# Mixer entry: earlier loads of three weight blocks, splits in another order, GpSimd without splits

### What is the reference?

```python
def rms_norm(x, g):
    y = x * lax.rsqrt(jnp.mean(x * x, axis=-1, keepdims=True) + RMS_EPS)
    return y * g

def swiglu(x, w1, w2):
    z = x @ w1
    return (jax.nn.silu(z[..., :FFN_HIDDEN]) * z[..., FFN_HIDDEN:]) @ w2      # @ w2: the down-projection

h = h + 0.5 * rms_norm(swiglu(rms_norm(h, ffn1_norm_pre), ffn1_w1, ffn1_w2), ffn1_norm_post)
u = rms_norm(h, mix_norm_pre)
z = u @ w_in                      # columns: attention q, k, v; mLSTM q, k, v, gates; merge gates
...
```

### What does the change do?

Three things. The five `w_raw` buffers trade places, so that blocks 1, 2 and 3 lie over ring buffers of the down-projection that are read for the last time some steps before its end; their loads wait for those reads (`down_split`) in place of the last read of all. The splits that GpSimd did for blocks 3, 5 and 8 go to VectorE. ScalarE and VectorE take splits and norms in another order, in which the splits follow the order in which TensorE uses the blocks.

```diff
--- before.py
+++ after.py
@@ -102,7 +102,7 @@
 WO_ORDER = ((0, 0), (0, 1), (1, 0), (1, 1), (2, 0), (3, 0), (2, 1), (3, 1))
 SPLIT = 4
 
-POOL_LO_NORM = (B_AQ + 3, B_KV + 1, B_MQ + 2)
+POOL_LO_NORM = ()
 POOL_LO_SIG = tuple(B_SIG + n for n in (0, 1, 2, 4)) + tuple(range(B_SIG + 5, B_UT + SPLIT, 2))
 POOL_LO_MERGE = ()
 POOL_LO = POOL_LO_NORM + POOL_LO_SIG + POOL_LO_MERGE
@@ -221,7 +221,7 @@
         junk = at("junk", 148, [P, 2, D], BF16)
         w_hi = at("w_hi", 152, [P, SPLIT, 1024], F32R)
         w_lo = at("w_lo", 168, [P, SPLIT, 1024], F32R)
-        w_raw = [at(f"w_raw{n}", 184 + 4 * n, [P, 1024]) for n in range(RAW)] + \
+        w_raw = [at(f"w_raw{n}", kb, [P, 1024]) for n, kb in enumerate((184, 192, 196, 200, 188))] + \
                 [at(f"w_raw{RAW + n}", kb, [P, 1024]) for n, kb in enumerate((108, 112, 116, 120, 124, 132, 140, 144))]
 
         ident = at("ident", 204, [P, P])
@@ -402,7 +402,7 @@
                 sp.wait_ge(*left_done(UNITS - 1, "P2"))
             elif b < RAW:
 
-                sp.wait_ge(f1_lo, ITEMS_ALL)
+                sp.wait_ge(*down_split(FREED[b - 1]) if b - 1 < len(FREED) else (f1_lo, ITEMS_ALL))
             src = stream[b]
             nk, n = src.shape[1], src.shape[2]
             sp.dma_start(w_raw[raw_slot(b)][:, 0:nk * n].rearrange("p (k n) -> p k n", k=nk), src
@@ -418,7 +418,7 @@
             slot = raw_slot(b)
             before = 0
             if slot:
-                before = len(DOWN_LOADS[slot - RAW if slot >= RAW else slot - 1 + NB::DOWN_RAW]) + (slot >= RAW)
+                before = len(DOWN_LOADS[slot - RAW if slot >= RAW else NB + slot % 4::DOWN_RAW]) + (slot >= RAW)
             return raw_loaded[slot], 16 * (before + len(raw_users(b)) + 1)
 
         def split_hi(act, b):
@@ -572,12 +572,21 @@
 
             return DOWN_LOADS.index((step, DOWN_QUARTERS[down_product(step)][0])) + n
 
+
+        FREED = (154, 155, 157)
+
+        def down_split(q):
+
+            step, _ = DOWN_LOADS[q]
+            assert down_product(step) == "P2"
+            return f1_lo, UNIT_ITEMS + 2 * step + q - down_load(step, 0) + 1
+
         def down_raw_of(q):
             return down_raw[q % DOWN_RAW][:, :]
 
         def down_in(q):
             n = q % DOWN_RAW
-            return raw_loaded[RAW + n if n < NB else n - NB + 1], 16 * (q // DOWN_RAW + (2 if n < NB else 1))
+            return raw_loaded[RAW + n if n < NB else (n - NB - 1) % 4 + 1], 16 * (q // DOWN_RAW + (2 if n < NB else 1))
 
         def down_sum_done(step):
             return f1_sum, len(SUMS) * UNITS + step - GROUPS + 1
@@ -1185,7 +1194,7 @@
         SQUARES = [(0, 0), (1, 0), (0, 1), (1, 1), (2, 0), (3, 0), (2, 1), (3, 1), (4, 0), (5, 0), (6, 0), (7, 0), (4, 1),
                    (5, 1), (6, 1), (7, 1)]
 
-        INVERSES = [(0, 0), (1, 0), (0, 1), (1, 1), (2, 0), (3, 0), (2, 1), (3, 1), (4, 0), (5, 0), (6, 0), (4, 1), (7, 0),
+        INVERSES = [(0, 0), (1, 0), (0, 1), (1, 1), (2, 0), (3, 0), (2, 1), (3, 1), (4, 0), (5, 0), (6, 0), (7, 0), (4, 1),
                     (5, 1), (6, 1), (7, 1)]
 
         def norm_col(kind, i, second):
@@ -1260,10 +1269,6 @@
 
                     pool.wait_ge(*step_done(STEPS - 1))
                     nc.gpsimd.memset(q_st[:, :, :, :], 0.0).then_inc(qst_zero, 1)
-                    for b in POOL_LO_NORM[:2]:
-                        split_lo_pool(pool, b)
-            for b in POOL_LO_NORM[2:]:
-                split_lo_pool(pool, b)
             pool.wait_ge(*consumed(B_MG - SPLIT))
             for w in (w_hi, w_lo):
                 nc.gpsimd.memset(w[:, B_MG % SPLIT, :].bitcast(F32), 0.0).then_inc(gate_zeroed, 1)
@@ -2581,20 +2586,20 @@
 
             splits = splitter(hi, act, 2)
 
-            splits(3)
+            splits(B_KV)
             square_root(act, 4, 0)
             square_root(act, 5, 0)
+            splits(B_KV + 1)
             square_root(act, 6, 0)
-            splits(B_KV)
             square_root(act, 7, 0)
-            splits(B_KV + 1)
+            splits(B_MQ)
+            queries_left(act)
+            splits(B_MQ + 1)
             square_root(act, 4, 1)
-            queries_left(act)
             square_root(act, 5, 1)
-            splits(B_MQ)
+            splits(B_MQ + 2)
             square_root(act, 6, 1)
             square_root(act, 7, 1)
-            splits(B_MQ + 1)
             keys_values_left(act)
             splits(B_MQ + 3)
             mix_keep(act, 4)
@@ -2694,16 +2699,19 @@
 
             splits = splitter(lo, dve, 2, POOL_LO)
 
-            splits(2)
+            dve.wait_ge(f1_lo, ITEMS_ALL)
+            splits(3)
             last_out()
+            splits(B_KV)
             post_norm(dve, 4)
             post_norm(dve, 5)
-            splits(B_KV)
+            splits(B_KV + 1)
             post_norm(dve, 6)
+            post_norm(dve, 7)
+            splits(B_MQ)
             pre_norm(dve, 4)
-            post_norm(dve, 7)
             pre_norm(dve, 5)
-            splits(B_MQ)
+            splits(B_MQ + 2)
             pre_norm(dve, 6)
             pre_norm(dve, 7)
             splits(B_MQ + 3)
```

### Where does the old version spend its time?

The page is one execution under the profiler, slowest core; times in us unless marked ns, Lnnn a source line. Parts: engine busy times, 40 slices in busy tenths (PEclk is TensorE's granted clock), DMA queues, the critical chain, the costliest instruction groups (busy, mean ns, idle before and its releaser), DMA issues.

```text
span 1101.0 us, 13528 instructions; the slowest of 8 cores (1085.0 to 1101.0 us)
## 1 busy us (share of the span) xinstructions
PE 1029.6 (94%) x4781; PEld 849.7 (77%) x4781; DVE 810.3 (74%) x1058; ACT 550.6 (50%) x851; POOL 234.8 (21%) x178
## 2 busy tenths in 40 slices
PE   4889999999999999999999999689989999879996
PEld 3668888888888888887888878588767788668875
DVE  5767667666776676676788796675977946999987
ACT  5543333333333333344444564544464746678875
POOL 2602212202220221220000030536243410230000
PEclk9899999999999999999999999889989999999999
DMA  8024233233423332589876644675145487989992
GB/s 229 4 67 124 77 112 118 98 86 106 134 67 115 115 112 79 169 219 299 249 251 192 211 160 153 175 208 185 45 115 159 147 287 195 314 300 317 307 341 102
DMA packets 128179, 185.63 MB, mean 169 GB/s; under 512 B 8842, under 2 KB 65216, under 8 KB 128112
## 3 DMA queue, kind: packets, MB, share of 16 engines
q1 hardware_dynamic: 119664, 154.50, 46.0%
q0 software_dynamic: 8448, 30.27, 8.5%
HBM read 159.83 MB, written 24.90 MB: 168 GB/s over the span
## 4 chain that ended last, share of the span: by engine, by line
PE 69%; DVE 17%; DMA 6%; issue 3%; ACT 3%; POOL 0%; SPq 0%; DVEq 0%; ACTq 0%; POOLq 0%
PE acc L449 22%; PE acc L451 22%; PE acc L450 21%; DVE w_lo L435 5%; DMA w_raw<-ffn_w 3%; DVE item_lo L851 2%; DVE keys L1541 2%; DMA down_raw<-ffn_w 2%; ACT w_hi L431 1%; DMA x_in<-x 1%; PE acc L1698 1%; PE acc L1692 1%; PE acc L2217 1%; DMA w_raw<-w_in 1%; PE acc L1297 1%
## 5 line engine op out<-in xcount | busy, mean ns | idle before, releaser
L435 DVE TENSOR_TENSOR w_lo<-w_raw,w_hi 128x1024 fp32r<-128x1024 f32 x131 | 177.7, 1379 | 43.4 <-ACT w_hi L431 40.8
L431 ACT ACTIVATE w_hi<-w_raw 128x1024 fp32r<-128x1024 f32 x150 | 156.9, 1058 | 68.4 <-PE acc L451 47.9
L449 PE MATMUL acc<-S_hi,item_hi 128*128 128x512 f32 x352 | 137.7, 391 | 0.2 <-DVE S_lo L668 0.2
L450 PE MATMUL acc<-S_lo,item_hi 128*128 128x512 f32 x352 | 137.4, 390 | 0.0
L451 PE MATMUL acc<-S_hi,item_lo 128*128 128x512 f32 x352 | 137.3, 390 | 0.0
L449 PE MATMUL acc<-item_hi 128*128 128x512 f32 x308 | 121.2, 394 | 3.3 <-DVE item_lo L851 3.3
L451 PE MATMUL acc<-item_hi,item_lo 128*128 128x512 f32 x308 | 120.6, 392 | 0.0
L450 PE MATMUL acc<-item_lo,item_hi 128*128 128x512 f32 x308 | 120.4, 391 | 0.0
L851 DVE TENSOR_TENSOR item_lo<-item_f,item_hi 128x512 fp32r<-128x512 f32 x88 | 75.9, 862 | 59.2 <-ACT item_hi L836 59.2
L449 PE MATMUL acc<-A_hi,item_hi 128*128 128x512 f32 x264 | 104.8, 397 | 5.2 <-ACT p_x L976 3.8
L851 DVE TENSOR_TENSOR item_lo<-down_raw,item_hi 128x512 fp32r<-128x512 f32 x110 | 86.5, 809 | 27.4 <-ACT item_hi L836 27.1
(11 more groups left out here) (362 smaller groups left out, 2144.7 us busy)
## 6 DMA issues: line engine op xcount, KB each, us to landing
w_raw<-ffn_w SPq DMA_DIRECT2D x66, 512.0 KB, 11.4
w_raw<-w_in SPq DMA_DIRECT2D x46, 512.0 KB, 5.6
quarter<-ffn_w SPq DMA_DIRECT2D x88, 256.0 KB, 4.0
down_raw<-ffn_w SPq DMA_DIRECT2D x88, 256.0 KB, 5.5
down_raw<-hid_dram SPq DMA_DIRECT2D x77, 256.0 KB, 4.7
hid_dram<-hid_sum POOLq DMA_DIRECT2D x11, 1024.0 KB, 5.8
hid_dram<-hid_f POOLq DMA_DIRECT2D x11, 512.0 KB, 3.2
x_in<-x SPq DMA_DIRECT2D x8, 512.0 KB, 10.9
```

What stands on the lines that cost most here:

```text
L431: nc.scalar.activation(w_hi[:, b % SPLIT, :], w_raw[raw_slot(b)][:, :], ACT.Copy).then_inc(whi_ready, 1)
L435: nc.vector.tensor_tensor(w_lo[:, b % SPLIT, :], w_raw[raw_slot(b)][:, :], w_hi[:, b % SPLIT, :].bitcast(F32), ALU.subtract).then_inc(wlo_ ...
L449: nc.tensor.matmul(acc, a_hi, b_hi, start=first, stop=False, skip_group_check=more)
L450: nc.tensor.matmul(acc, a_hi, b_lo, start=False, stop=False, skip_group_check=more)
```

### How long did it take before?

| what | value |
|---|---|
| time, median of 3 runs | 1097.58 us |
| profiled execution, its own time | 1102.83 us |
| its span (slowest core, core 2) | 1101.0 us |
| spans of the eight cores | 1085.0 to 1101.0 us |
| busy: PE, DVE, ACT, POOL | 94%, 74%, 50%, 21% of the span |
| PE busy and granted clock, slice 26 of 40 (688 to 716 us) | 6 and 8 tenths |
| PE busy and granted clock, slice 27 of 40 (716 to 743 us) | 8 and 8 tenths |
| at the entry, VectorE: split of one block; one norm scaling; the two last adds of the down-projection | 1.22 us; 1.28 us; 2.35 us |

### Faster or slower?

The kernel now needs 0.7% less time.

| | before | after |
|---|---|---|
| time, median of 18 runs each | 1099.49 us | 1092.59 us |
| ratio after to before, 95% interval | | 0.993 (0.9912 to 0.9948) |
| profiled execution, its own time; its span | 1102.83; 1101.0 us | 1096.11; 1094.2 us |
| entry stretch, mean of 8 cores (range) | 55.7 us (54.2 to 58.5) | 46.7 us (46.4 to 48.0) |
| TensorE's waits in it, mean (range) | 11.8 us (10.7 to 13.6) | 4.5 us (4.1 to 5.7) |

The account below looks back on a forecast made before the run. TensorE bounds the span, but at the mixer's entry waits for weight low parts; 690.2 + 14.9 + 6 + 1.5 puts block 7 at 712.6, some 12 us earlier; less 1.5, about 10.5 us off gives 1087.0 us (1082.0 to 1092.5).

Parts of the forecast that it names:

- TensorE's waits for weight parts, 11.8 us: At the mixer's entry TensorE idles 11.8 us for low parts of weight blocks: 10.0 for VectorE's, 1.8 for GpSimd's.
- the later work moves with this point: Behind block 7, gates, spill of u and later weights should move with its start; about 10.5 us go.
- block 1 was late for its load: At the mixer's entry, block 1's load lands only at 688.9 us, after ScalarE has waited 5.3.
- an early load removes the first waits: Blocks 1 to 3 load before the down-projection ends at 690.2, so the first query blocks should need no wait.
- GpSimd's splits, 2.5 us where VectorE's take 1.2: At the mixer's entry, GpSimd's slower splits make blocks late and delay its residual adds.
- VectorE's list sets block 7: After the down-projection, two last adds, four splits and six norm scalings, 14.9 us on VectorE, set block 7.
- the collisions with GpSimd's adds: Before block 7, VectorE's scalings slow beside GpSimd's adds: about 2 us for each of three, 6 in the sum.
- the hand-overs over ScalarE: Hand-overs before block 7, 1.5 us in the sum that puts it at 712.6.
- The step from block 7 to the time: Block 7 at 712.6, some 12 us before 724.5, less 1.5, takes about 10.5 us off the time.
- 1.5 for waits on ScalarE's late copies of keys and values: ScalarE copies keys and values only after the last roots; 1.5 us taken off the 12 gained at block 7.
- The rival: Early loads slow the down-projection's last loads, VectorE's norms finish no earlier; near 1100 us; within 0.2% 0.07, slower 0.05.

### Why was the prediction right in direction and too large in size?

The main cause of the gain is the pair of two parts: VectorE splits all of the entry's weight blocks, and it splits them in the order in which TensorE uses them, between the norms. TensorE's waits behind the down-projection fell from 11.8 to 4.5 us, its busy time there from 43.9 to 42.2 us with the granted clock at 0.96 in place of 0.91 on most cores, and the stretch from the end of the down-projection to the end of the gates from 55.7 to 46.7 us. With the early loads in place the four combinations took 53.6 us (old order, splits on GpSimd), 57.3 (old order, splits on VectorE), 52.1 (new order, splits on GpSimd) and 46.7 (both): 6.9 of the 9.0 us come from the pair, while the move alone costs 3.7 and the order alone brings 1.5. The early loads are the remaining 2.1 us. Within the order, the places of blocks 3 and 5 and the earlier splits of blocks 6 and 7 were not taken apart.

Point by point:

- That TensorE's waits for weight parts, 11.8 us, were what could be removed here: right. 7.3 of them went. That the later work moves with this point: right. From the end of the gates to the end of the span six of the cores take 353.0 us on the mean, where the eight took 353.6 before (the other two cores had a lower clock near the end).
- That block 1 was late for its load, and that an early load removes the first waits: right, and small. With the loads alone the stretch shortened by 2.1 us, and with the whole change but late loads it was 2.3 us longer than with early ones.
- That GpSimd's splits, 2.5 us where VectorE's take 1.2, were a reason by themselves because they delay the residual adds: wrong as a reason by itself. Moved to VectorE and nothing else changed, the first add started 5 to 8 us behind the down-projection in place of 12 to 16, and the stretch became 3 us longer (58.9 us). In the old order VectorE then splits block 3 behind the first two norm scalings, and block 5 only behind both norms of two token blocks; with the loads early TensorE waited 4.3 us for block 3 and 7.9 us for block 5. What GpSimd had done was badly placed, but it ran beside those norms.
- That VectorE's list sets block 7, by 2.35 us of adds, four splits and six scalings: right. From the end of the down-projection to block 7's split VectorE was never idle for longer than 0.16 us. Put at 22.4 us behind that end (712.6 less 690.2), TensorE's block 7 began at 24.1 on the slowest core, 24.2 on the mean.
- The term of the sum that was mis-sized is the collisions with GpSimd's adds, taken as three of about 2 us, 6 us in all. It was four: scalings of 3.53, 3.24, 3.53 and 3.21 us where 1.28 is the undisturbed time, 8.4 us together. With 8.4 in place of 6 the same sum gives 24.8, against 24.1 measured. That it was this term, and not the hand-overs over ScalarE, was shown by putting the four adds on VectorE: every scaling took 1.28 or 1.29 us, the waits fell to 2.2 us and the stretch to 43.8 us, though VectorE had four more operations of 1.23 us to do.
- The step from block 7 to the time, 12 us less 1.5 for waits on ScalarE's late copies of keys and values, 10.5 in all: the 1.5 never came. From the start of block 7 TensorE ran for 22.3 us to the end of the gates before, and for 22.3 after on seven of eight cores. The 12 was 9.2 on the mean of the cores (block 7 at 33.4 and 24.2 us behind the end of the down-projection): 1.8 us of the difference is the list that was put too short, and 0.9 comes from working it out on one core, whose block 7 came at 34.3. That 1.5 us was taken off for a wait that did not exist brought the sum nearer to the measured 9.0 by luck.
- The time: 7.7 us (5.7 to 9.7), an interval that holds the 9.0 and not the 10.5. Applied to the 1097.58 us that the forecast of 1087.0 started from, the ratio gives 1089.9 us, inside the range of 1082.0 to 1092.5 and nearer to its upper end; the plain median after, 1092.59 us, lies 0.1 us above that end.
- The rival, that early loads slow the end of the down-projection and VectorE is no earlier done: nothing of it was seen. The down-projection ended at 683.8 us on the mean of the cores after and at 685.4 before, the kernel with the loads alone was not slower, and VectorE had block 7 done 10 us earlier behind that end on the slowest cores.

The Trainium skill has the collision in its page "SBUF — State Buffer", section "Who interferes with whom": a VectorE instruction with two SBUF inputs and a GpSimd instruction that reads SBUF exclude each other, and the later one is blocked until the earlier is done. The trace agrees that one of the two stands still: the scaling that began at 691.24 us, with an add running since 690.14, ended at 694.48, 1.09 us behind the end of that add, and it took 3.24 us in place of 1.28. Which of the two came first the records do not always show: the scaling that is recorded from 686.48 us was the one held (3.53 us), by an add recorded from 686.51.

### What carries over to other kernels?

Moving work off a slow engine pays only if the engine that takes it does it at the place where the consumer needs it: look at the order on the receiving engine before counting the move as a gain. When a list of one engine sets a point, count every operation of another engine that holds it up, one for one, and do not assume that some will miss. Ask, too, whether the engine does the work in less time itself than it loses beside the other. A change of three parts is best judged by a mark-to-mark stretch in the trace of every core; here that told parts of 2 us apart.

### What did the runs show that I had not expected?

The collision of VectorE and GpSimd costs the side that is held most of the other's operation, so little is gained by running them side by side. Each add on GpSimd cost VectorE 2.1 us on the mean (8.4 us for four), more than the 1.23 us in which VectorE does the add itself. An add on GpSimd took 2.40 us when nothing held it and 3.25 when a split on VectorE (689.92 to 691.13 us) held it, while the four adds done on VectorE took 1.23 us each and ended the collisions; the stretch was 2.9 us shorter for it. ScalarE's operations beside them, 1.04 to 1.06 us each, showed none of this.
